# Reordering the sums and low parts of a gated feed-forward: loop entry, loop slot and down entry

## The edit

In VectorE's loop, `first_with_sixth` goes ahead of `block_low(6)`, `block_low(6)` ahead of `with_seventh`, `block_low(1)` between `with_seventh` and `gate_late`, and `block_low(0)` behind `gate_sum`. At the entry, GpSimd makes the last difference of the activations only once five low parts of the first slot are counted, and ScalarE's SiLU of the second pair goes behind the high parts of blocks 2 to 5. At the down entry, the low parts of gated columns 2 and 3 go ahead of the low part of the third weight.

```diff
@@ -680,6 +680,7 @@
                 fourth_sum(1, 0)
                 pool.wait_ge(s_sum_done, at(s_sum_done, layer, 3))
                 pool.wait_ge(s_lo_done, at(s_lo_done, layer, 3))
+                pool.wait_ge(blk_lo, at(blk_lo, layer, 5))
                 pool.tensor_tensor(s_sum[:, 0], h_part(0, 1), s_sum[:, 1], ALU.subtract).then_inc(s_sum_done, 1)
                 gated(0, 0)
                 third_sum(1, 1)
@@ -1284,9 +1285,9 @@
                 block_high(0, 1, 1)
                 block_high(1, 1, 1)
                 s_high(3)
-                gate_silu(None, 1)
                 for n in range(2, 6):
                     block_high(n, 1, 1)
+                gate_silu(None, 1)
                 with act.Fori(1, NSP // 2) as i:
                     for e in range(2):
                         column_mid(i, e, 0)
@@ -2018,13 +2019,13 @@
                         gate_early(i, e)
                         column_conv(i, e, 0)
                         column_conv(i, e, 1)
+                        first_with_sixth(*after(i, e))
                         block_low(6, *after(i, e))
+                        with_seventh(*after(i, e))
                         block_low(1, i + 1, e)
-                        block_low(0, i + 1, e)
-                        first_with_sixth(*after(i, e))
-                        with_seventh(*after(i, e))
                         gate_late(*after(i, e))
                         gate_sum(*after(i, e))
+                        block_low(0, i + 1, e)
                         value_early(*after(i, e))
                         for n in range(2, 5):
                             block_low(n, i + 1, e)
@@ -2047,10 +2048,10 @@
                 value_late(last, 1)
                 gate_early(last, 1)
                 column_conv(last, 1, 0)
-                split_lo(W_DOWN0 + 2, layer)
                 column_conv(last, 1, 1)
                 for kt in (2, 3):
                     down_low(0, kt, m_lo[:, kt, :], m_hi[:, kt, :])
+                split_lo(W_DOWN0 + 2, layer)
                 split_lo(W_DOWN0 + 3, layer)
                 dve.wait_ge(blk_mm, at(blk_mm, layer, PROD * NSP))
                 for gi in range(G_DOWN):
```

## What the kernel has to compute

```python
def _conv_ffn(h, w_up, conv_w, conv_b, w_down):
    T = h.shape[1]
    u = h @ w_up                                    # D_MODEL 1024 -> 2 * D_FF 5632
    pad = CONV_W // 2
    up = jnp.pad(u, ((0, 0), (pad, pad), (0, 0)))
    u = sum(up[:, i:i + T] * conv_w[i] for i in range(CONV_W)) + conv_b
    a, gate = jnp.split(u, 2, axis=-1)
    return (jax.nn.silu(gate) * a) @ w_down
```

## Baseline

| | |
|---|---|
| time, median of 3 | 1617.04 us (1616.11 to 1618.12) |
| the profiled execution's own time | 1614.98 us |
| its span | 1613.2 us |
| TensorE matmul busy | 1575.6 us (98%) |
| VectorE busy | 1279.2 us (79%) |
| ScalarE busy | 793.4 us (49%) |
| GpSimd busy | 381.5 us (24%) |
| granted TensorE clock | 1.00 |

### Its profile

One profiled execution on the slowest core, in us unless ns is written; L12 is line 12 of the kernel. 1 busy time (PEld: TensorE's weight loads), 2 busy tenths in 40 slices (PEclk: granted clock), 3 DMA queues, 4 the chain that ended last, 5 costly groups with the idle time before them and its releaser, 6 DMA issues.

```text
span 1613.2 us, 28313 instructions
## 1 busy us (share of the span) xinstructions
PE 1575.6 (98%) x9688; PEld 1386.5 (86%) x9688; DVE 1279.2 (79%) x2255; ACT 793.4 (49%) x1483; POOL 381.5 (24%) x302
## 2 busy tenths in 40 slices
PE   8999999999999999999999999999999999999998
PEld 6788897788899999887878889967799999997886
DVE  7876587867999999966668556988689999998575
ACT  6432235638655565533373323274665565563333
POOL 0031043001455555200000400700035455541000
PEclk9999999999999999999999999999999999999999
DMA  9343265351222222454414414736313222235451
GB/s 369 131 131 97 87 224 174 85 165 53 66 86 83 82 87 85 149 157 157 150 40 144 137 53 137 261 100 153 72 43 100 78 91 78 91 91 171 129 183 66
DMA packets 65494, 195.04 MB, mean 121 GB/s; under 512 B 15361, under 2 KB 16769, under 8 KB 65153
## 3 DMA queue, kind: packets, MB, share of 16 engines
q1 hardware_dynamic: 50114, 175.54, 35.2%
q10 hardware_dynamic: 15296, 18.39, 3.5%
HBM read 187.05 MB, written 6.85 MB: 120 GB/s over the span
## 4 chain that ended last, share of the span: by engine, by line
PE 77%; DVE 12%; issue 3%; ACT 3%; DMA 2%; ACTq 1%; DVEq 0%; SPq 0%
PE bank L2083 13%; PE bank L2084 13%; PE bank L2085 13%; PE bank L2550 9%; PE bank L2552 9%; PE bank L2551 9%; DMA raw<-in_stream 2%; DVE w_lo L1940 1%; DVE w_lo L1353 1%; PE bank L2363 1%; PE bank L2350 1%; PE bank L2105 1%; PE bank L2423 1%; PE bank L2247 1%; DVE ada_sq L1364 1%
## 5 line engine op out<-in xcount | busy, mean ns | idle before, releaser
L777 ACT ACTIVATE w_hi<-raw 128x1024 fp32r<-128x1024 f32 (+1 forms) x120 | 123.2, 1029 | 394.0 <-PE bank L2085 329.9
L1353 DVE TENSOR_TENSOR w_lo<-raw,w_hi 128x1024 fp32r<-128x1024 f32 (+1 forms) x128 | 156.9, 1231 | 166.9 <-ACT w_hi L777 166.6
L2083 PE MATMUL bank<-w_hi,aT_lo 128*128 128x512 f32 x560 | 226.3, 404 | 2.3 <-DVE aT_lo L1786 2.0
L2084 PE MATMUL bank<-w_lo,aT_hi 128*128 128x512 f32 x560 | 221.3, 395 | 0.0
L2085 PE MATMUL bank<-w_hi,aT_hi 128*128 128x512 f32 x560 | 220.9, 394 | 0.0
L2550 PE MATMUL bank<-aT_hi,w_lo 128*128 128x322 f32 x640 | 199.3, 311 | 7.8 <-DVE u L1951 4.6
L2551 PE MATMUL bank<-aT_lo,w_hi 128*128 128x322 f32 x640 | 198.7, 311 | 0.0
L2552 PE MATMUL bank<-aT_hi,w_hi 128*128 128x322 f32 x640 | 198.1, 310 | 0.0
L1251 ACT ACTIVATE w_hi<-raw 128x512 fp32r<-128x512 f32 x200 | 117.8, 627 | 93.2 <-POOL raw L660 93.2
L2083 PE MATMUL bank<-w_hi,m_lo 128*128 128x512 f32 x400 | 158.8, 397 | 2.9 <-DVE m_lo L1985 2.6
L2084 PE MATMUL bank<-w_lo,m_hi 128*128 128x512 f32 x400 | 157.3, 393 | 0.0
(11 more groups left out here) (275 smaller groups left out, 3817.1 us busy)
## 6 DMA issues: line engine op xcount, KB each, us to landing
raw<-in_stream SPq DMA_DIRECT2D x304, 512.0 KB, 3.6
lead<-in_lead SPq DMA_DIRECT2D x16, 512.0 KB, 10.5
bias<-in_bias ACTq DMA_DIRECT2D x8, 896.0 KB, 10.8
na_v<-vn ACTq DMA_DIRECT2D x2, 1280.0 KB, 5.7
x<-in_xs SPq DMA_DIRECT2D x4, 512.0 KB, 12.4
vt<-na_v ACTq DMA_DIRECT2D x16, 128.0 KB
gb_mix<-gates ACTq DMA_DIRECT2D x2, 1024.0 KB, 5.0
gb_ffn<-gates ACTq DMA_DIRECT2D x8, 256.0 KB, 4.5
```

Of the source, the lines that this page charges most:

```text
L777: act.activation(w_hi[:, g % 4, 0:n], raw[:, s % 4, 0:n], ACT.Copy).then_inc(hi_done, 1)
L1353: dve.tensor_tensor(w_lo[:, g % 4, 0:n], raw[:, s % 4, 0:n], w_hi[:, g % 4, 0:n].bitcast(F32), ALU.subtract).then_inc(raw_free[s % 4], 1)
L2083: pe.matmul(out, ll, rh, start=start, stop=False)
L2084: pe.matmul(out, lh, rl, start=False, stop=False)
```

## On the chip

Run time went up by 2.7%.

The changed kernel takes 1661.58 us (median of 4, 1660.9 to 1662.95) against 1617.58 us before (median of 4 runs beside it): the ratio is 1.0272, 95% interval 1.0254 to 1.029. It is 44.0 us slower.

A forecast was written before the change was run, and what follows sets the result against it. TensorE was taken to bound the kernel. A 13.0 us ring against 12.44 loses 22 us over both loops, the later down entry 2, the entry gives back 3 or less: about 23 us slower, 1640 us, range 1620 to 1652.

The forecast's parts named there:

- TensorE bounds the loop, which can only become longer: Block loop: TensorE busy 218.00 of 218.00 us, 12.44 us a slot, so the loop can't become shorter there, only longer.
- The idle time: VectorE's loop slot: after low part 0 only value_early (about 0.45 us) fills about 2.1 us, leaving some 1.65 us idle.
- The ring from VectorE's low part 0 over GpSimd and ScalarE back to VectorE: Loop slot: the round VectorE, GpSimd, ScalarE, VectorE takes about 13.0 us, against TensorE's 12.44.
- The wait for ScalarE ahead of the convolution: VectorE's loop slot: a term of about 0.3 us in the 13.0 us slot.
- The work: VectorE's loop slot: seven low parts at 0.6 us, seven sums at 0.45 and two convolutions at 3.7 make 11.0 us.
- The entries give back 3 us, less where VectorE sets the pace: Layer entries: sums taken ahead of low parts shorten TensorE's waits by perhaps 3 us in all, less where VectorE paces.
- The later down entry costs 2 us: Down entry: it comes later, which adds another 2 us to the loop's loss.
- The other side, fewer collisions and no chained sums bring the ring under 12.44 us: Loop slot: ring under 12.44 us, only entries count, time 1613 us; chance of faster by over 0.2% is 0.11.
- 22 had been forecast: Block loops: 0.6 us lost in each of 18 slots in each of two layers, 22 us.
- its 23 us in sum: Whole kernel: loop loss and later down entry, less what the entry gives back, make it about 23 us slower, 1640 us.

## Review

### Why the direction was right and the size was not

The main cause of the 44 us is the wait of GpSimd's third sum for low part 0, which the change put behind the sums of the PSUM banks. The third sum and ScalarE's high part of block 2 take about 2.0 us after low part 0 (502.95 to 504.90), and only then can VectorE make block 2's low part. Before, VectorE filled that time with four sums and `value_early`, after with `value_early` alone. It stands idle 1.53 or 1.73 us in every slot, the slot becomes 13.71 us long where TensorE needs 12.44, and TensorE waits. Three measurements show it. The reordered loop slot alone took 1666.8 us and everything but it 1613.58. With low parts 0 and 1 of the changed kernel in each other's place the time stayed at 1661.45 us, and in that same order it fell to 1626.89 when the third sum had to wait only for the low part whose source it overwrites. And with two sums put back behind low part 0 the idle time fell to 0.60 us and 0.80, the slot to 12.78 us and the time to 1629.14; with three of them, to 1614.64.

Point by point:

- **TensorE bounds the loop, which can only become longer.** Right: it was full before, and with the slot put back it is full again, 218.00 of 218 us.
- **The idle time, predicted 1.65 us a slot.** Right: 1.53 and 1.73 in turn, mean 1.63.
- **The ring from VectorE's low part 0 over GpSimd and ScalarE back to VectorE, predicted at about 13.0 us a slot.** This is the step that failed: it measured 13.71 in layer 0 and 13.82 in layer 1. The mechanism was right, but two terms of its sum were too small. The wait for ScalarE ahead of the convolution was put at 0.3 us, from a row of a slot in which VectorE had just waited 0.34 us for TensorE, so a part of that delay was hidden; once VectorE sets the pace nothing hides it, and it is 0.66 to 0.75 us (0.81 in layer 1). The work was put at 11.0 us; 13.71 less 1.63 less 0.70 leaves 11.4. Most of the rest is low parts of blocks 2 to 4, 2.14 or 2.34 us for three where three in a row without GpSimd took 1.89 (at 522.53 of the kernel before): GpSimd's fourth sum runs as they start. So a slot lost 1.27 us against TensorE's 12.44 and not 0.6; over the 17 intervals between the sums of 18 slots the loop of layer 0 grew by 23.3 us (209.9 to 233.2, since before VectorE caught up and took 12.35 us an interval), where 11 a layer had been forecast. In layer 1 it grew by 25.0.
- **The entries give back 3 us, less where VectorE sets the pace.** Right with the old slot, where the entry and down entry brought 3.3 us. In the changed kernel the entry gave more and not less: from the activations' first sum to the `gate_sum` of slot (1, 1), VectorE needed 38.4 us against 41.8, 3.35 us less in each layer (1.3 of them come with the reordered loop slot alone), and TensorE's waits in the entry are gone. The reordered down entry showed nothing with the old slot, where TensorE's wait on m_lo was 2.9 us against 2.6 before; with the reordered slot it took that wait from 2.0 us, without the new down entry, to 0.9.
- **The later down entry costs 2 us.** It was 2.3 us in layer 0 (15.65 us from the last `gate_sum` of the loop to that of the last slot, 13.36 before) and 2.4 in layer 1, 4.7 in all. It too comes from the loop slot: 15.66 us with the slot reordered alone, 13.37 with the old slot in the changed kernel.
- **The other side, fewer collisions and no chained sums bring the ring under 12.44 us.** It did not happen: collisions moved and did not become fewer. Low part 6 took 0.68 us instead of 1.01 or 0.73, but those of blocks 2 to 4 took 2.14 or 2.34 instead of 2.00 or 1.89, and the mean of a low part stayed (0.758 us before, 0.762 after). There was also little to win: the forecast held a length, 0.758, against a distance from start to start, 0.6; a low part alone is 0.68 long, so that collisions came to about 0.08 us for each.

The row of the kernel before from which the 0.34 us of waiting for TensorE is read (`bank L1981` is `gate_early`):

```profile
500.88 0.50 DVE L1981 TENSOR_TENSOR bank<-bank,u 128x322 f32<-128x322 f32 x1 [0.34 <-PE bank L2552]
```

The sum over both layers, read on VectorE from the activations' first sum to the last `gate_sum`: 48.2 us lost in the loops (23.25 and 24.99) where 22 had been forecast, 4.7 behind them where 2 had been, and 6.7 won at the entries. There the forecast had 3 us, less where VectorE sets the pace, and its 23 us in sum leave 1 (with all 3 the sum is 21). The measured sum is 46.2 us. The spans of the two profiled executions lie 45.9 us apart (1659.1 and 1613.2); the medians lie 44.0 apart, since the profiled execution before was one of the quicker ones. So the loop was forecast less than half as dear as it was, and the larger gain at the entries hid a part of that.

The Trainium skill, in "Perfetto Trace Analysis", section Optimization Strategy, advises to look for the gaps of the engine of interest, find the semaphore that ends them and what will update it. Followed so, the trace agrees step by step: TensorE waits for line 1966 (`gate_sum`, 30.8 us), VectorE for line 1252 (`block_high`, 58.9 us), ScalarE for line 660 (the third sum, 162.7 us), and line 660 for VectorE's line 1941 (`block_low`, 3.75 us ahead of the sum at 503.04), which closes the ring.

### What to carry to other kernels

When an instruction is moved back in an engine's order, look at what other engines wait for it and follow that path until it comes back to the same engine; the instructions that stood behind it were filling that round trip. Such a ring sets the pace although each of its engines is idle part of the time, so busy shares do not show it; the sum of its steps must be held against the period of the bounding engine, and a wait read in a loop that another engine paces can be too small (0.31 us here, where it became 0.66 to 0.81), since waiting for that engine hides a part of it. A semaphore that counts several things makes a consumer wait for the last of them: here, waiting at each sum only for the low part that it needs took out 34.6 us without touching VectorE's order.

### What the runs showed of the hardware

A low part (VectorE, both inputs in SBUF) was lengthened when a GpSimd instruction was already running as it started, by 0.14 us less than the time that the GpSimd instruction still had to go. With the third sum waiting for low part 0 alone, three low parts that began at 511.52 met a sum that ran until 512.57, 1.05 us, and took 2.80 us where 1.89 is usual, 0.91 more. Low part 1 of that run began at 510.12 against a sum until 510.65, 0.53 us, and took 0.39 more than its 0.68. In the changed kernel 0.39 us of overlap (504.90 to 505.29) went with 0.25 more. In the kernel before, low part 6 at 505.37 met GpSimd's product (`gated`) until 505.84, 0.47 us, and took 0.33 more. A sum of VectorE with an input in PSUM, where TensorE's products stand, was not lengthened: `with_seventh` took 0.49 us at 508.03 of the kernel before, inside GpSimd's third sum of 507.67 to 508.96. The old slot, with its PSUM sums behind low part 0, thus kept the low parts away from the third sum, though not from `gated` and not always from the fourth sum (2.00 us for three low parts at 510.09). The rows of the kernel before:

```profile
505.37 1.01 DVE L1940 TENSOR_TENSOR w_lo<-raw,w_hi 128x512 fp32r<-128x512 f32 x1
...
508.03 0.49 DVE L1956 TENSOR_TENSOR u<-bank,u 128x322 f32<-128x322 f32 x1
...
522.53 1.89 DVE L1940 TENSOR_TENSOR w_lo<-raw,w_hi 128x512 fp32r<-128x512 f32 x3
...
504.26 1.58 POOL L669 TENSOR_TENSOR m<-m,cvg 128x642 f32 x1
```

By the Trainium skill, "SBUF — State Buffer", section Who interferes with whom, a VectorE instruction with two SBUF inputs contends with a GpSimd instruction that reads SBUF, and one with at most one SBUF input, outside VectorE's 2-port modes, does not; the traces agree on both, with the numbers above.

TensorE's clock fell after a short wait. In layer 0 of the changed kernel TensorE was idle 2.47 us behind 680.25; these are the granted clocks of that stretch (the column ahead of the last two), and matmuls ahead of and behind the wait:

```profile
678.00:680.00 2.00, 2.00 (x16) 1.99 (x14) 2.00 (x6) 0.53 (x1) 0.00 (x0) 1.00 0.78 250
...
682.00:684.00 2.00, 1.28 (x7) 1.31 (x8) 2.00 (x3) 1.92 (x3) 0.94 (x1) 0.87 0.67 141
684.00:686.00 2.00, 2.00 (x9) 1.90 (x8) 1.89 (x4) 0.40 (x1) 0.00 (x0) 0.50 0.40 137
686.00:688.00 2.00, 2.00 (x9) 1.59 (x8) 1.41 (x4) 2.00 (x5) 0.00 (x0) 0.77 0.80 252
688.00:690.00 2.00, 2.00 (x10) 1.65 (x9) 2.00 (x6) 0.69 (x1) 0.00 (x0) 1.00 0.68 236
```

```profile
679.94 0.31 PE L2553 MATMUL bank<-aT_hi,w_hi 128*128 128x322 f32 x1
682.72 0.38 PE L2551 MATMUL bank<-aT_hi,w_lo 128*128 128x322 f32 x1 [2.47 <-DVE u L1966]
...
684.09 0.47 PE L2552 MATMUL bank<-aT_lo,w_hi 128*128 128x322 f32 x1
684.36 0.47 PE L2553 MATMUL bank<-aT_hi,w_hi 128*128 128x322 f32 x1
```

At 0.50, the 1.2 GHz level, the matmuls start 0.27 us apart, where it is 0.148 at 2.4 GHz. From the clocks 0.87, 0.50 and 0.77 over three stretches of 2 us, about 1.7 us of full-speed time were lost (2 x (0.13 + 0.50 + 0.23)), an estimate from these rows. It fell once more behind layer 1's loop (0.94 on average from 1480 to 1510 us). In the difference of the two kernels this cost does not stand out: from the last `gate_sum` of layer 0 to the first sum of the activations in layer 1 the changed kernel took 523.2 us and the one before 524.3, and from the last `gate_sum` of layer 1 to the end both took 164.8. A wait of 2.3 us at the entry of the kernel before, in layer 0, was followed by 1.00 throughout; one of 2.2 us at the same place, in the changed kernel with the old slot, by 0.86 (430 to 436 us) and 0.79 (436 to 440), so what decides it stays open. The Trainium skill, "TensorE: Matmul & The Clock Gate", section Why this matters for your kernels, advises to keep TensorE free of idle gaps, but only of gaps longer than these; here the clock fell after 2.47 and 2.2 us, and the measurement decides.
